# A gated linear recurrence as a software pipeline on one core: its unit ends, unit beginnings and gates cut into steps that lie one level apart

**Trace summary.** One profiled execution on the slowest core, in us unless ns is written; L12 is line 12 of the kernel. 1 busy time (PEld: TensorE's weight loads), 2 busy tenths in 40 slices (PEclk: granted clock), 3 DMA queues, 4 the chain that ended last, 5 costly groups with the idle time before them and its releaser, 6 DMA issues. The chain is left out here.

```text
span 4107.7 us, 58958 instructions
## 1 busy us (share of the span) xinstructions
PE 3628.5 (88%) x24258; PEld 3000.3 (73%) x24258; DVE 1471.5 (36%) x2838; ACT 1448.4 (35%) x2532; POOL 1375.6 (33%) x1196
## 2 busy tenths in 40 slices
PE   8989999999899999887767668999997877569999
PEld 7767888887678888766556468888885666458887
DVE  3334422234344222424444445111133455533113
ACT  4344423343444233425333334211132444433222
POOL 3312444444124444211233232322322123333443
PEclk9999999999999999988778779999998988779999
DMA  3142322221423322110212321221211011112322
GB/s 122 51 135 82 103 93 93 86 94 54 137 83 100 106 93 85 66 42 16 75 63 63 104 72 31 67 66 56 70 52 64 26 34 32 37 42 67 98 92 72
DMA packets 308622, 300.18 MB, mean 73 GB/s; under 512 B 6730, under 2 KB 306052, under 8 KB 308100
## 3 DMA queue, kind: packets, MB, share of 16 engines
q1 hardware_dynamic: 307876, 296.15, 22.3%
q10 hardware_dynamic: 480, 0.26, 0.0%
HBM read 292.19 MB, written 2.10 MB: 72 GB/s over the span
## 5 line engine op out<-in xcount | busy, mean ns | idle before, releaser
L546 POOL TENSOR_TENSOR w_lo<-w_raw,w_hi 128x512 fp32r<-128x512 f32 (+1 forms) x912 | 1090.9, 1227 | 2106.1 <-ACT w_hi L186 2106.1
L708 PE MATMUL banks<-b_h,w_hi 128*128 128x512 f32 (+1 forms) x1728 | 626.3, 362 | 10.1 <-DVE b_h L2199 6.3
L709 PE MATMUL banks<-b_h,w_hi 128*128 128x512 f32 (+1 forms) x1728 | 612.7, 355 | 0.0
L710 PE MATMUL banks<-b_h,w_lo 128*128 128x512 f32 (+1 forms) x1728 | 609.2, 353 | 0.0
L186 ACT ACTIVATE w_hi<-w_raw 128x1024 fp32r<-128x1024 f32 (+1 forms) x472 | 420.4, 938 | 355.8 <-PE banks L710 277.9
L708 PE MATMUL banks<-a_h,w_hi 128*128 128x512 f32 (+1 forms) x1312 | 511.1, 390 | 4.2 <-POOL w_lo L546 4.2
L710 PE MATMUL banks<-a_h,w_lo 128*128 128x512 f32 (+1 forms) x1312 | 503.1, 383 | 0.0
L709 PE MATMUL banks<-a_h,w_hi 128*128 128x512 f32 (+1 forms) x1312 | 499.7, 381 | 0.0
L708 PEld LDWEIGHTS banks<-b_h,w_hi 128*128 128x128 f32 x1728 | 335.7, 194 | 64.8 <-ACT b_h L186 13.6
L710 PEld LDWEIGHTS banks<-b_h,w_lo 128*128 128x128 f32 x1728 | 335.9, 194 | 48.2
L709 PEld LDWEIGHTS banks<-b_h,w_hi 128*128 128x128 f32 x1728 | 336.0, 194 | 47.1 <-issue 1.5
(11 more groups left out here) (348 smaller groups left out, 6673.6 us busy)
## 6 DMA issues: line engine op xcount, KB each, us to landing
w_raw<-w_in SPq DMA_DIRECT2D x52, 1024.0 KB, 5.1
w_raw<-w_mod SPq DMA_DIRECT2D x48, 1024.0 KB, 5.2
w_raw<-w_up SPq DMA_DIRECT2D x44, 1024.0 KB, 5.1
w_raw<-w_ffn_in SPq DMA_DIRECT2D x40, 1024.0 KB, 5.1
w_raw<-w_down SPq DMA_DIRECT2D x16, 1024.0 KB, 5.2
w_raw<-w_in SPq DMA_DIRECT2D x32, 512.0 KB, 3.7
w_raw<-w_ffn_out SPq DMA_DIRECT2D x16, 768.0 KB, 4.8
w_raw<-w_ffn_out SPq DMA_DIRECT2D x16, 640.0 KB, 4.4
```

Of the source, the lines that this page charges most:

```text
L546: pool.engine.tensor_tensor(slab.home[1][:, flat], k.raw[slab.n % 2][:, flat], slab.home[0][:, flat].bitcast(F32), ALU.subtract).then_inc( ...
L708: nc.tensor.matmul(out, w_hi, x_hi, start=first, stop=False)
L709: nc.tensor.matmul(out, w_hi, x_lo, start=False, stop=False)
L710: return nc.tensor.matmul(out, w_lo, x_hi, start=False, stop=last)
```

**Timings so far.**

| | us |
|---|---|
| median of 3 runs | 4112.14 (4101.0 to 4112.31) |
| the profiled execution | 4108.97 |
| its span, first to last instruction | 4107.7 |
| PE busy in the span | 3628.5 (88%) |
| DVE, ACT, POOL busy | 1471.5, 1448.4, 1375.6 |
| first recurrence, 1993.0 to 2426.7 | 433.7, of which PE is busy 297.9 |
| second recurrence, 3339.6 to 3645.7 | 306.1, of which PE is busy 202.8 |

**Reference program.**

```
def gla_chunkwise(q, k, v, log_f, s0):          # per head; chunks of 64 tokens
    bcum = cumsum(log_f)
    o_inter = (q * exp(bcum)) @ state
    scores = einsum('tk,sk,tsk->ts', q, k, exp(bcum_t - bcum_s))   # s <= t
    o_intra = scores @ v
    state = state * exp(b_last) + (k * exp(b_last - bcum)).T @ v

def hgrn2_scan(q, v, z, lb, s0, reverse):
    f = lb + (1 - lb) * sigmoid(z);  k = 1 - f;  log_f = log(f)

hgrn_out(o, g) = rms_norm(o, hg_onorm) * silu(g);   q = silu(..)
```

**Patch.**

- A step of two or more handovers becomes several step types. `Gated` becomes `GateExp` (ACT), `GateClip` (DVE), `GateLog` (ACT) and `GateDone` (DVE), each put one filler piece after the one before; the result banks of q and g are held until `GateDone`. The gain of `ModColumns` becomes `ModGain`, one piece later. `Floor`, `LogKeys`, `EndDecays`, `EndOut` and `HeadRoot` are cut in the same way.
- `begin()` and `end()` yield frames of two parts, a front and a back. A frame is for one level; the parts of the following frame come one level later.
- In `run`, a step is: all fronts of the units under way, all backs, the level's piece, the filler. A unit's end begins at level 0 of the next unit and may run on into the one after.
- The filler of a head is its projections f and q, then the modulation, then b, v and g; its rate is set for each head so that it lasts for 12 levels, at least 1.0 (first layer 1.0, 1.5, 1.0, 1.0; second 1.0, 1.17, 1.0).
- After the last level the frames left over are emptied one after another with filler between them.

The core of the diff (of the rewritten functions mostly the new lines; the old ones are printed above):

```diff
-                for u in uses:
+                for u in () if held else uses:
...
+        gain.append(ModGain(l, s, use))
+        return [ModColumns(row, use, copied)]
+
+    def gains():
+        steps = gain[:]
+        gain.clear()
+        for step in steps:
+            k.banks.give(step.use)
+        return steps
...
-        piece += steps + [ModSlab(slab, slab.done)]
+        piece += gains() + steps + [ModSlab(slab, slab.done)]
...
+    piece += columns(*pending)
+    yield Tail(piece + gains())
...
+        pieces = chain_of(self.part(hc, name) for name in names if name != "v" or hc % 2 == 0)
+        while True:
+            late = self.late_gates()
...
+            self.gates.append([GateClip(gate), GateLog(gate), GateDone(gate)])
+            return [GateExp(gate)]
...
+    def late_gates(self):
+
+        steps = [gate.pop(0) for gate in self.gates]
+        self.gates = [gate for gate in self.gates if gate]
+        for step in steps:
+            if isinstance(step, GateDone) and step.gate.name not in "fb":
+                for use in step.gate.uses:
+                    self.k.banks.give(use)
+        return steps
...
-        yield [Keys(self, u)]
-        yield [Floor(self, u)]
-        yield [LogSums(self, u)]
+        yield [Keys(self, u)], []
+        yield [], [Floor(self, u)]
         use = k.banks.take()
-        yield [SamePairs(self, u, use)]
+        yield [Logs(self, u)], [LogSums(self, u), SamePairs(self, u, use)]
         k.banks.give(use)
         u.masked, u.scored = use, [(k.on["gla_spread"], u.id)]
-        yield [LogKeys(self, u, use), SameMasked(self, u, use, self.near_free)]
-        self.near_free = self.near_free[1:] + [[(k.on["gla_spread"], u.id)]]
+        free, self.near_free = self.near_free, self.near_free[1:] + [[(k.on["gla_spread"], u.id)]]
+        yield [LogKeys(self, u, use)], [SameMasked(self, u, use, free)]
+        yield [], [KeySums(self, u)]
...
     def end(self, hc, d):
...
+        yield [EndGaps(self, u, kd, (after, self.decays_free))], []
+        groups = (range(0, 3), range(3, 6))
+        turned = [k.banks.take() for _ in groups]
+        yield [EndRest(self, u, kd)], [EndTurn(self, u, kd, group, use) for group, use in zip(groups, turned)]
...
+        for use in turned:
+            k.banks.give(use)
+        self.ex.append((kd, [filled(k, turned[-1])]))
+        yield [], copies
...
         sums = [k.banks.take(), k.banks.take()]
...
         self.keys_free[u.n] = [filled(k, sums[1])]
+        if d == 1:
+            free["q"] = [(k.on["gla_in_query"], u.id)]
+        yield [EndDecays(self, u)], [EndQueries(self, u), EndSums(self, u, order, sums, turned)]
         states, after = self.ex.pop(0)
...
         for use in sums:
             k.banks.give(use)
         self.decays_free = [emptied(k, sums[1])]
...
+        yield [], [EndStates(self, u, order, sums, states, after)]
+        uses = [k.banks.take() for _ in self.bank_tiles]
+        self.ex.append((states, [filled(k, uses[-1])]))
+        self.scores_free[d] = free["fb"[d]] = [filled(k, uses[-1])]
+        if (hc, d) == (0, 1):
+            self.v_free[2] = [filled(k, uses[-1])]
+        yield [], [EndOut(self, u, order, states, tiles, use, sums) for tiles, use in zip(self.bank_tiles, uses)]
+        for use in uses:
             k.banks.give(use)
...
+        u.summed = [emptied(k, use) for use in uses]
...
+        yield [], [EndAdded(self, u, tiles, use) for tiles, use in zip(self.bank_tiles, uses)]
...
             return
...
         uses = [k.banks.take() for _ in range(self.sides)]
+        yield [HeadSquare(self, u, buf, after)], [HeadSums(self, u, buf, uses)]
         for use in uses:
             k.banks.give(use)
...
+        yield [HeadRoot(self, u, buf, uses)], [HeadOut(self, u, buf)]
...
     def run(self, beside, after):
...
+        first = [front + back for front, back in self.begin(0, 0)]
         yield first[0] + first[1] + first[2] + [MakeMasks(self)] + first[3] + first[4]
...
         stages = [self.decays, self.queries, self.pairs, self.masked]
...
         def filler_of(hc):
...
             if hc + 1 < HGH:
...
+                yield from self.project(hc + 1, "fq")
+            yield from beside[hc][1]()
+            if hc + 1 < HGH:
+                yield from self.project(hc + 1, "bvg")
+        def advance(under_way):
+            frames = [next(one, ((), ())) for one in under_way]
+            return [step for front, _ in frames for step in front], [step for _, back in frames for step in back]
+        under_way, filler, owed, rate = [], iter(()), 0.0, 0.0
+        levels = pipeline([(u, lv) for u in units for lv in range(LEVELS)], stages)
+        for step in range(len(units) * LEVELS + len(stages) - 1):
             n, lv = divmod(step, LEVELS)
...
+            if lv == 0:
+                under_way = under_way[-2:] + [self.end(*units[n - 1])] * (n > 0)
+                if n + 1 < len(units):
+                    under_way.append(self.begin(*units[n + 1]))
+                if n % 2 == 0 and n < len(units):
+                    filler, owed = filler_of(n // 2), 0.0
+                    pieces = beside[n // 2][0] + (8 + (n // 2 % 2) * (ST + CT) if n // 2 + 1 < HGH else 0)
+                    rate = max(pieces / (2 * LEVELS - 2), 1.0)
+            front, back = advance(under_way)
+            yield front + back
+            yield next(levels)
+            owed += rate
             while owed >= 1:
                 owed -= 1
                 yield next_piece(filler)
...
+            if lv == LEVELS - 1 and n % 2 and n + 1 < len(units):
+                yield from filler
+        front, back = advance(under_way)
+        while front or back:
+            yield front + back
+            yield next_piece(filler)
+            front, back = advance(under_way)
+        yield from filler
```

More of the change, by code:

```diff
@@ L2076 @@
 ModRow = namedtuple("ModRow", "use row after")
-ModColumns = namedtuple("ModColumns", "l s row use copied")
+ModColumns = namedtuple("ModColumns", "row use copied")
+ModGain = namedtuple("ModGain", "l s use")
 def modulation_steps(k, n, rows, after):
-    pending, piece, freed = None, [], [after, after]
+    pending, gain, piece, freed = None, [], [], [after, after]
     def columns(i, row, copied):
@@ L2730, in keep_v @@
                                       after=self.v_free[hc + 1])]
[L2732 to L2737, removed]
+        if name == "v":
+            return project_tokens(k, "v", self.hx, [slice(i * P, (i + 1) * P) for i in range(ST + CT)], keep_v, 2)
+        return project(k, name, 1, self.hx, spans if name in "fb" else spans[0:self.sides], keep, held=name not in "fb")
+    def late_gates(self):
[6 more added lines that the diff above has]
+        return steps
     def set_up(self, after):
@@ L2855, in run @@
         yield self.set_up(after)
-        first = list(self.begin(0, 0))
+        first = [front + back for front, back in self.begin(0, 0)]
         yield first[0] + first[1] + first[2] + [MakeMasks(self)] + first[3] + first[4]
@@ L2861, in run @@
         stages = [self.decays, self.queries, self.pairs, self.masked]
-        def between(n):
-            begin = self.begin(*units[n + 1]) if n + 1 < len(units) else iter(())
-            end = None
-            for lv in range(LEVELS):
-                piece = list(next(begin, []))
-                if lv >= 2 and n:
-                    end = end or self.end(*units[n - 1])
-                    for _ in range(1 if lv < 4 else 2):
-                        piece += next(end, [])
-                yield piece
@@ L2875, in filler_of @@
         def filler_of(hc):
-            yield from beside[hc]()
             if hc + 1 < HGH:
-                yield from self.project(hc + 1)
-        others, filler, owed = iter(()), iter(()), 0.0
-        for step, piece in enumerate(pipeline([(u, lv) for u in units for lv in range(LEVELS)], stages)):
-            yield piece
-            n, lv = divmod(step, LEVELS)
-            if lv == 0 and n % 2 == 0 and n < len(units):
-                filler, owed = filler_of(n // 2), 0.0
-            if lv == 0 and n < len(units):
-                others = between(n)
-            yield next(others, [])
-            owed += 1.5 if self.sides == 2 else 1.1
+                yield from self.project(hc + 1, "fq")
@@ L2892, in run @@
                 yield next_piece(filler)
-            if lv == LEVELS - 1:
-                yield from others
-                if n % 2:
-                    yield from filler
-        yield from self.end(*units[-1])
+            if lv == LEVELS - 1 and n % 2 and n + 1 < len(units):
[5 more added lines that the diff above has]
+            front, back = advance(under_way)
@@ L2919, in scalar_gated, with scalar_gate_log @@
+def scalar_gate_log(k, act, st):
+    whole, at = gate_whole(st.gate)
+    on = k.on["gate_soft"]
     act.wait_ge(k.on["gate_clip"].sem, k.on["gate_clip"].at(at))
@@ L3518, in second_layer, with chain_of @@
```

(3 more changed lines are left out.)

214 lines of the change are left out of this document (107 added, 107 removed).

**Effect.** The edit saved 3.3% of the run time.

The changed kernel takes 3973.82 us (3969.39 to 3979.43), the kernel before in the same runs 4112.23: a ratio of 0.9667, with a 95% interval of 0.9642 to 0.9692. The forecast was 3985, its range 3900 to 4090. The span of the profiled execution went from 4107.7 to 3973.4.

The account below looks back on a forecast made before the run. PE (TensorE) was taken to bound the two recurrences, idle 239 us of 740. Terms -79 - 15 - 25 - 14 + 6 = -127 us took the profiled 4108.97 to 3982, forecast as 3985; range 3900 to 4090.

Parts of the forecast that it names:

- Ends, -79 forecast: Units' ends: producers and consumers a level apart cut 107.7 us of PE waits to 12 plus 17; -79 us.
- kind (a): PE's waits inside a unit's end for copies, exponential of the rest, states and square; 107.7 us, forecast 25 to 35 after.
- Pairs, -25: Level loop's pairs: gates in four steps and spread filler take three tenths of 83.0 us; -25 us, ends 0 and -58.
- Columns, -15: Modulation's columns behind DVE's row copy: later pieces behind other PE work take half of 29.7 us; -15 us.
- Clock, -14: Recurrences: less idle raises PE's mean granted clock from 0.75 to 0.78; -14 us, ends -54 and +80.
- Order, +6: Frames ahead of a level's own steps cost 1.50 us in each of four little-filled units; +6 us, at most +24.
- the +17: DVE's query gaps blocked by POOL's key gaps on shared ports, in each of 16 units; +17 us, not in the sum.
- the 1.80 us of standing still go: Gates in four steps: DVE and ACT no longer stand still 1.80 us at a handover, hidden by projection between.
- Rival B: Waits move into the levels, only half the ends' and columns' waits gained, none of the pairs'; about 4060 us, chance 0.19.
- Rival C: Thinner filler leaves short idle stretches everywhere and the clock falls to 0.60; about 4080 us, chance 0.07.
- Rival D: Filled levels are a serial chain keeping 9.7 and 8.0 us, so spread filler slows; about 4190 us, chance 0.09.
- Rival F: Pairs sharing a frame wait as before, 17 us worse than the sum; 4002 us, within the forecast's 0.60 chance.

Follow-up runs that it names:

- only_ends: Changed kernel with gates whole again and the filler in the order and rate of before; 4024.7 us, ratio 0.9797.
- y_apart: Changed kernel with the pairs that share a frame set a level apart, in-queries moved beside the copies; 3972.5 us, ratio 0.9677.
- x_fill: Changed kernel with the filler in the order and rate of before; 4014.6 us, ratio 0.9771.
- x_gates: Changed kernel with each gate whole again in one place; 3987.4 us, ratio 0.971.
- x_gain: Changed kernel with the modulation's gain again right behind its columns; 3984.8 us, ratio 0.9699.
- x_front: Changed kernel with the frames of ends and beginnings behind the level's own piece; 4007.1 us, ratio 0.9754.
- x_ends: Changed kernel with the ends' frames packed again, two in a level, still ahead of the level; 4001.8 us, ratio 0.9734.
- only_fill: Changed kernel with ends packed again and the frames of ends and beginnings behind the level's own piece; 4003.1 us, ratio 0.9743.
- b_rate: Kernel before with only the filler's rate of the changed kernel; 4102.1 us, ratio 0.9985.
- y_both: Changed kernel with all pairs of an end a level apart and the modulation's columns one more piece later; 3976.6 us, ratio 0.968.
- y_last: Changed kernel with all pairs of an end a level apart and columns a piece later in the recurrence alone; 3968.2 us, ratio 0.9655.
- x_rate: Changed kernel with the filler's rate of before, its order as changed; 3989.5 us, ratio 0.9702.

**Why the prediction was right, and where its steps were not.**

The time came out 11 us below the forecast, but the terms did not come out as written: the ends gave 31 us less than forecast, pairs and clock 16 and 24 more. That they nearly cancel is luck. And the ends' and the pairs' terms did not come about where the prediction has them, as told below.

- **Ends, -79 forecast.** The three kinds of waits named were the right place: they fell by 48 + 41 + 15 = 104 us, the idle time by 102. Of kind (a) only 48 went. The step that failed is "20 x 0.84 = 17" for the pairs that share a frame: the turns' wait is 2.3 us each, 6.3 at the most, since the exponential first waits for its own turn on ACT, as in the end shown. The states' wait stayed too. And the frames do not act where the term has them: in only_ends, with gates and filler of before, 98 us of kind (a) are left, and 85 us are gained all the same, with 54 us less of the pairs' waits. And y_apart shows that such a term can't be read as time at all: 36 us of these waits were taken away, and as much time was idle in front of other instructions.
- **Pairs, -25.** Measured -41, inside its ends, but not by the mechanism given, the gates in four steps and the matmuls of the spread filler: with the filler of before the pairs' waits are 34.7 us (x_fill), with whole gates 39.9 (x_gates), with both 29.0 (only_ends). They fell with what only_ends keeps; which part of that did it was not tried apart.
- **Columns, -15.** Measured -15. The reason given, later pieces behind other PE work, is not shown: x_gain speaks for the split of the gain, to which the prediction gave nothing, as the reason for 10 of it, but the same waits move by as much in versions that keep the split.
- **Clock, -14.** Measured -38. The clock rose to 0.86, not 0.78; the term was mis-sized, in the direction of its end of -54 at 0.88. Its own working gives 407 / (0.72 + 0.28 / 1.6) = 455 at 0.86, which is -46, so the working holds within 8 us; what it had wrong is the clock.
- **Order, +6.** The sign was wrong: the place ahead of the level is worth 33 us with the rest as changed (x_front), and 1 with the ends packed (x_ends and only_fill). The query gaps on DVE, the line of the earlier trace rows, did not become slower beside POOL:

```profile
L3127 DVE TENSOR_TENSOR b_u<-b_r_f x56: 414/546/1511, 1999.6 to 3471.6; 128x384 f32<-128x384 f32 x28, 128x256 f32<-128x256 f32 x28
```

  The Trainium skill, page "SBUF — State Buffer", section "SBUF: two separate sides", has a VectorE operation with two SBUF inputs and a GpSimd operation exclude each other; the spread from 414 to 1511 ns still agrees with that, but the +17 worked out beside it did not come.
- **Gates.** Undone they cost 14 us (x_gates), though not at the pairs, and "the 1.80 us of standing still go" holds for one half. On DVE the waits before the last step of a gate fell from 46.7 (L2942, L2946) to 20.9 (L2998, L3002), while those before the clip (L2935, now L2977) rose from 32.7 to 62.1: DVE's clip stands where ACT's exponential is late. (Sums of the waits view from the start of the first recurrence to the end of the second.) The largest of them, before:

```profile
DVE b_r_q L2935 <- ACT b_r_q L186: 14.3, 3, 4.8
...
DVE b_r_f L2942 <- ACT b_r_f L186: 12.6, 7, 1.8
DVE b_r_b L2942 <- ACT b_r_b L186: 12.5, 7, 1.8
```

  and in the changed kernel:

```profile
DVE b_r_g L2977 <- ACT b_r_g L186: 23.9, 6, 8.0
...
DVE b_r_f L2977 <- ACT b_r_f L186: 18.1, 6, 9.7
...
DVE b_r_b L2977 <- ACT b_r_b L186: 15.4, 6, 3.7
```

- **Elsewhere.** The 6.6 us between the recurrences were not forecast. PE's idle time there is what it was (79.8 and 79.9 us); the busy time of the same 5012 matmuls rose from 833.1 to 839.6, at a granted clock of 0.95 in place of 0.96. So they go with the clock and not with a wait. With whole gates (x_gates and only_ends) the stretch takes 912.8 and 912.6, in the kernels with late gates 913.2 to 922.8; why the clock differs stays open.

Rival B (waits move into the levels) is ruled out as the main case, the pairs' waits fell; that a wait moves when its cause is taken away is what y_apart shows, but to the sums and the columns more than into the levels. Rival C is ruled out by the clock. Rival D: a level of the two middle heads shown costs 96.2 / 14 = 6.9 us in the first layer and 70.9 / 14 = 5.1 in the second, below its 8.4 and 5.6. That the second recurrence of b_rate is 2 us longer says little of it, since its rate hardly differs from before. Rival F is half true, its two waits stayed, but they cost nothing that could be won by setting them apart.

What stays open: of the single parts only the rate was put into the kernel before. only_fill is 106 us faster than before, b_rate 6. Between the two lie the filler's order, the gates, the gain, the finer steps of beginning and end and the end's start at level 1. Undone singly from the changed kernel, order and rate are 41, gates 14 and gain 11; which of them makes the rest of the 100 was not tried apart.

**What to carry to other kernels.**

A sum of waits in front of instructions of an in-order engine says which stretch can be packed, not what each wait is worth: bound a gain by the idle time of the whole stretch, and expect a wait that is removed alone to come back elsewhere (y_apart, y_both). Nor does the place of a wait say which change will take it away: the frames of ends and beginnings, with their earlier place, took most of the pairs' waits (only_ends). Here the place of the filler weighed more than how thinly it is spread: the rate alone gave 6 us in the kernel before and 16, at the edge of what can be told, in the changed one, order and rate together 41. Give the rise of TensorE's clock a term of its own when idle time goes: here it was over a quarter of the gain.

**What the runs showed of the hardware.**

That equal work gets different clocks: the first recurrences of y_both and y_last differ in PE's order by one piece of projection in each of three heads, and their 4113 matmuls took 260.4 us at a granted clock of 0.90 and 274.1 at 0.84, with 72.2 and 67.9 us of idle time. Executions of one kernel differ too: x_rate took 3970.6 us at a mean clock of 0.946 over the span and 3994.9 at 0.938. So the clock in one profile is not that of the order alone. Over all kernels PE's busy time in the first recurrence is the shorter the higher the clock, from 297.9 at 0.75 through 286.4 at 0.81 and 276.8 at 0.85 to 260.4 at 0.90, but the clock does not follow the idle time alone: x_rate had 75.8 us of it at 0.82, y_apart 74.8 at 0.87. The Trainium skill, page "TensorE: Matmul & The Clock Gate", section "A second HAM failure mode: psum-queue depth-cycling", tells of short idles between groups of matmuls that make the clock swing between its two levels. What makes it swing here the runs do not show; that it falls with thinner filler, as rival C had it, they speak against: it rose, from 0.82 in x_rate to 0.87 in the changed kernel.
